# A two-layer diffusion backbone on one core: layer 0's gate and up products by seven quarter products

## The chip, the cores and the metric

The kernel runs on one core of one Trainium2 chip. The metric is the device time of one execution in microseconds (us), as the median of three runs. A core has TensorE for matrix products (PE in the profile, its weight loads PEld), VectorE (DVE), ScalarE (ACT), GpSimd (POOL) and SyncE (SP), which here only issues transfers. Each runs its own list of instructions in order, and they wait for each other by semaphores.

## What is computed

Tokens stand in columns: 512 latent tokens (NX) and 256 context tokens, together 768 (T), with 1024 features in 8 tiles (KT) of 128 (P). Layer 0 works on all 768, layer 1's output part and its feed-forward network (FFN) on the 512.

```python
def swiglu(h, w1, w3, w2):
    return (jax.nn.silu(h @ w1) * (h @ w3)) @ w2

for l in range(DEPTH):                # DEPTH = 2
    mod_x = (sc @ ada_w[l] + ada_b[l])[:, None, :]
    sh1x, sc1x, g1x, sh2x, sc2x, g2x = jnp.split(mod_x, 6, axis=-1)
...
    x = x + g1x * ox
    x = x + g2x * swiglu(modulate(rms_norm(x, norm2_g[l]), sh2x, sc2x), ffn_w1[l], ffn_w3[l], ffn_w2[l])
return rms_norm(x, final_g)
```

The context tokens take the same steps in layer 0 with a conditioning of their own (`mod_c`). The hidden width is 2816, 22 tiles (FT) of 128. Every product is made to about fp32 accuracy from two parts of each factor: a high part (the value in the format fp32r) and a low part (what is left), as high x high + high x low + low x high, three instructions of TensorE for each 128x128 weight tile.

## The kernel before

The work is one list of weight blocks, `BLOCKS`, of 128 output rows each: 19 blocks `proj` of layer 0, then attention and a gated linear scan, 8 blocks `out`, the FFN of layer 0 in 3 groups of hidden tiles (`GROUPS`: all `w1` and `w3` blocks of a group, then 8 blocks `w2`), the same for layer 1. SyncE loads a block of weights into a ring of three (`raw`), ScalarE makes the high part (`high`, L938), GpSimd the low part (L902), TensorE multiplies (`block_products`, L2365: 8 input tiles x 3 x two column parts of 512 and 256 or 258).

The input of a product is x times gain and scale, without the root mean square: `scaled_out` (L1549) multiplies the result by 1/rms (`rs`), and the shift goes through as two further columns, whose product is added as a bias. TensorE so starts the FFN of either layer without waiting for the mean of squares.

Layer 1's FFN, from its fourth hidden tile on (`PLAIN` = 3 tiles go the plain way), makes `w1` and `w3` of a hidden tile together: the 2x2 block product (w1, w3 rows; input halves) x (input halves; token halves) is done by seven quarter products instead of eight (`product`, L2890; a `unit` is one hidden tile). For that the token inputs are made whole (scaled by 1/rms and shifted), four sums of token quarters (T1 to T4) and for each unit four sums of weight quarters (S1 to S4) are formed and split into high and low parts. VectorE forms three of the weight sums and their low parts, GpSimd the fourth and the low parts of the others; ScalarE makes high parts, copies four products out of PSUM and applies silu. In each instruction such a product has half of the tokens as columns.

`late_modulation` (L1501) computes the 80 tiles of the conditioning vector that are needed later on VectorE, one or two products of 128x1024 for each, from weights that SyncE loads (`adr`). Before, 16 tiles of it are made during layer 0's `proj` blocks, 8 behind the `out` blocks and 56 behind the first blocks of layer 0's FFN, one each.

Of the kernel before, what the change touches and what calls it, by code (L numbers as in the profile page):

```python
# [22 lines left out]
P = 128  # L23
D = 1024
# [8 lines left out]
GROUPS = [[(0, 8), (8, 7), (15, 7)], [(0, 3), (3, 5), (8, 5), (13, 4), (17, 5)]]  # L33
PLAIN = 3
CH = 64
# [11 lines left out]
LATE_OUT = [1, 2, 1, 2, 1, 1]  # L47
N_LATE0 = sum(LATE_AT)
N_SHIFT2 = N_LATE0 + 8
N_GATE2 = N_SHIFT2 + 8  # L50

# [38 lines left out]
def blocks_of_the_stream():  # L90

    out = [dict(kind="proj", layer=0, m=m, nk=KT, tok=T) for m in range(19)]
    out += [dict(kind="out", layer=0, m=m, nk=KT, tok=T) for m in range(KT)]

    def ffn(layer, tok):
        for g, (h0, nh) in enumerate(GROUPS[layer]):
            for i in range(nh):
                out.append(dict(kind="w1", layer=layer, g=g, i=i, h=h0 + i, nk=KT, tok=tok))
                out.append(dict(kind="w3", layer=layer, g=g, i=i, h=h0 + i, nk=KT, tok=tok))
# [3 lines left out]
    ffn(0, T)  # L103

    out += [dict(kind="proj", layer=1, m=m, nk=KT, tok=T if m < 2 else NX) for m in range(10)]
    out += [dict(kind="out", layer=1, m=m, nk=KT, tok=NX) for m in range(KT)]
    ffn(1, NX)
    return out
# [3 lines left out]
NB = len(BLOCKS)  # L112
# [3 lines left out]
N1 = FIRST[("w1", 1)] + 2 * PLAIN  # L116
NW2 = len(GROUPS[1]) * KT
KH = KT // 2
HN = NX // 2


def pairs_of_weights():

    out = []
    unit = 0
    for g, (h0, nh) in enumerate(GROUPS[1]):
        for h in range(max(h0, PLAIN), h0 + nh):
            out.append(dict(kind="unit", g=g, h=h, n=unit, i=h - h0, first=h == max(h0, PLAIN), last=h == h0 + nh - 1))
            unit += 1
# [5 lines left out]
PAIRS = pairs_of_weights()  # L135
SUMS = ["S1", "S2", "S4"]
HI_PLACE = {"A11": 0, "A12": 1, "S2": 2, "S3": 3, "S1": 4, "A22": 5, "S4": 6}
HI_ORDER = ["A11", "S3", "S1", "S2", "A12", "S4", "A22"]
LO_ORDER = ["sum S3", "A11", "S3", "A12", "A22"]
FORM = {"B11": 0, "B21": 1, "B22": 2, "T1": 3, "T2": 4, "T3": 5, "T4": 6}  # L140
# [3 lines left out]
LAST_UNIT = [h0 + nh - PLAIN - 1 for h0, nh in GROUPS[1]]  # L144


def weight_of(kind, layer, **at):

    return next(n for n, b in enumerate(BLOCKS) if b["kind"] == kind and b["layer"] == layer
                and all(b[k] == v for k, v in at.items()))  # L150


def high_before(j):

    return sum(7 if p["kind"] == "unit" else 2 for p in PAIRS[:j])


def products_in_order():

    out = [(p["n"], x) for p in PAIRS if p["kind"] == "unit" for x in (1, 7, 6, 2, 5, 4, 3)]  # L160
    return {product: i for i, product in enumerate(out)}


PRODUCT_AT = products_in_order()


def low_before(j):

    return sum(len(LO_ORDER) if p["kind"] == "unit" else 2 for p in PAIRS[:j])

# [67 lines left out]
def build(nc, x_in, params, consts, masks, gkw_in, ada, adat, crow, weights, out):  # L238
    ctx = ExitStack()
    with ctx:  # L240
# [13 lines left out]
        def take(nbytes):  # L254
# [34 lines left out]
        rs = at("rs", [P, T], take(TILE))  # L289
# [5 lines left out]
        E = take(11 * TILE)  # L295
# [2778 lines left out]
```

## Time and profile before

| | |
|---|---|
| median of three runs | 1565.41 us (1564.6 to 1565.69) |
| the profiled execution | 1566.63 us, span of its trace 1564.8 us |
| TensorE busy | 1522.8 us, 97% of the span |
| VectorE, ScalarE, GpSimd busy | 884.1, 618.3, 572.9 us |
| layer 0's FFN | 405.5 to 964.2 us |
| layer 1's FFN | 1202 us to the end |

An engine's busy time counts the intervals in which it executes something. Matrix products overlap: one is listed with its whole latency, so that the rate has to be taken from the start of many in a row. "Idle before" is the time in which an engine had nothing to do ahead of an instruction, with what ended it behind the arrow.

### The profile page before, as it was taken

How to read it: one execution, taken by the hardware profiler on the slowest of the kernel's cores; microseconds unless marked ns; L12 is line 12 of the kernel's file. 1: busy time of each engine (PE TensorE's matmuls, PEld its weight loads, DVE VectorE, ACT ScalarE, POOL GpSimd, SP SyncE). 2: the span in 40 equal slices, each digit the busy share in tenths (PEclk: the TensorE clock that was granted, in tenths of full speed). 3: DMA queues.
4: the chain of work that ended last, by engine and by line, in shares of the span. 5: the costliest groups of instructions: out<-in, count | busy, mean ns of one | idle time of the engine just before them, and what ended most of it. 6: DMA issues, size and time to landing. Idle time of an engine off the chain costs nothing.

```text
span 1564.8 us, 25514 instructions
## 1 busy us (share of the span) xinstructions
PE 1522.8 (97%) x10533; PEld 1258.7 (80%) x10533; DVE 884.1 (56%) x1398; ACT 618.3 (40%) x944; POOL 572.9 (37%) x316
## 2 busy tenths in 40 slices
PE   6999999899999999999999999999999999999997
PEld 3888864478888888888888888865568899989896
DVE  5898777668456634333333233666724863636454
ACT  5744235563422211221122234335454553636354
POOL 0030036413233232332222223346554564646562
PEclk9999999999999999999999999999999999999999
DMA  9532110052333333333333221210003232322322
GB/s 376 219 119 70 45 38 1 3 197 100 108 111 131 131 112 135 118 124 135 137 133 128 74 78 58 82 41 1 1 28 105 79 131 91 113 91 95 121 83 80
DMA packets 46914, 157.51 MB, mean 101 GB/s; under 512 B 5040, under 2 KB 9520, under 8 KB 45264
## 3 DMA queue, kind: packets, MB, share of 16 engines
q1 hardware_dynamic: 46368, 155.69, 28.5%
q8 instruction: 84, 1.38, 0.4%
q0 software_dynamic: 432, 0.20, 0.1%
q14 instruction: 30, 0.25, 0.0%
HBM read 153.90 MB, written 2.10 MB: 100 GB/s over the span
## 4 chain that ended last, share of the span: by engine, by line
PE 84%; DVE 5%; issue 2%; ACT 1%; POOL 1%; DMA 0%; DVEq 0%; POOLq 0%
PE psum L2365 51%; PE psum L2890 12%; PE psum L2916 7%; PE psum L2613 3%; PE psum L2581 2%; PE psum L2512 1%; PE psum L2410 1%; DVE mx L1654 1%; PE psum L2587 1%; DVE osb L1758 1%; PE psum L2585 1%; PE psum L2583 1%; PE psum L2629 1%; PE psum L2441 1%; POOL acc L845 1%
## 5 line engine op out<-in xcount | busy, mean ns | idle before, releaser
L2365 PE MATMUL psum<-act,whi 128*128 128x512 f32 (+2 forms) x2560 | 556.5, 337 | 0.0
L902 POOL TENSOR_TENSOR wlo<-raw,whi 128x1024 fp32r<-128x1024 f32 (+1 forms) x100 | 242.8, 2429 | 600.7 <-ACT whi L938 600.7
L2365 PEld LDWEIGHTS psum<-act,whi 128*128 128x128 f32 x2560 | 394.5, 189 | 55.4 <-issue 1.8
L2365 PE MATMUL psum<-act,wlo 128*128 128x512 f32 (+2 forms) x1280 | 331.0, 335 | 0.0
L2365 PEld LDWEIGHTS psum<-act,wlo 128*128 128x128 f32 x1280 | 200.1, 189 | 26.8
L938 ACT ACTIVATE whi<-raw 128x1024 fp32r<-128x1024 f32 (+1 forms) x118 | 123.0, 1043 | 206.5 <-DMA raw<-weights_dram 206.1
L1501 DVE SCALAR_TENSOR_TENSOR product<-adr,cb 128x1024 f32<-128x1024 f32 x128 | 177.6, 1419 | 6.4 <-DMA adr<-adat_dram 3.4
L1549 DVE SCALAR_TENSOR_TENSOR tmps<-psum,rs 128x512 f32<-128x512 f32 (+1 forms) x100 | 49.4, 536 | 183.9 <-PE psum L2365 183.8
L2890 PE MATMUL psum<-fhi,fwhi 128*128 128x256 f32 x532 | 149.9, 282 | 0.8 <-ACT xT L1320 0.6
L2890 PE MATMUL psum<-flo,fwhi 128*128 128x256 f32 x532 | 149.5, 281 | 0.0
L1997 DVE SCALAR_TENSOR_TENSOR xT<-psum,mod,xT 128x512 f32<-128x512 f32 x72 | 42.5, 628 | 141.9 <-PE psum L2365 141.9
L1654 DVE TENSOR_REDUCE mx<-psum 128x4 f32<-128x1024 f32 (+2 forms) x68 | 78.8, 1159 | 50.1 <-PE psum L2512 38.6
L2890 PEld LDWEIGHTS psum<-fhi,fwhi 128*128 128x128 f32 x532 | 100.1, 188 | 1.5 <-ACT xT L1320 0.8
L2890 PEld LDWEIGHTS psum<-flo,fwhi 128*128 128x128 f32 x532 | 100.2, 188 | 0.1
L845 POOL TENSOR_TENSOR acc<-acc,probT 128x768 f32<-128x768 f32 (+2 forms) x46 | 88.9, 1932 | 21.0 <-ACT probT L1177 15.8
L1177 ACT ACTIVATE probT<-psum 128x1024 f32<-128x1024 f32 (+2 forms) x80 | 67.4, 850 | 66.5 <-PE psum L2587 47.2
L2365 PE MATMUL psum<-gh,wlo 128*128 128x512 f32 x352 | 91.2, 341 | 0.0
L2365 PE MATMUL psum<-gh,whi 128*128 128x512 f32 x352 | 91.1, 340 | 0.0
L2365 PE MATMUL psum<-gl,whi 128*128 128x512 f32 x352 | 89.6, 335 | 0.0
L874 POOL TENSOR_TENSOR fwlo<-fraw,fwhi 128x512 fp32r<-128x512 f32 x57 | 72.9, 1297 | 37.5 <-ACT fwhi L1306 37.5
L880 POOL TENSOR_TENSOR fwlo<-fraw,w2hi 128x640 fp32r<-128x640 f32 (+2 forms) x40 | 62.0, 1568 | 66.0 <-ACT w2hi L1316 66.0
L2613 PE MATMUL psum<-probT,vtok 128*64 128x512 f32 (+2 forms) x320 | 73.0, 536 | 1.1 <-DVE osb L1743 0.7
(271 smaller groups left out, 2522.9 us busy)
## 6 DMA issues: line engine op xcount, KB each, us to landing
raw<-weights_dram SPq DMA_DIRECT2D x118, 512.0 KB, 3.8
adr<-adat_dram SPq DMA_DIRECT2D x80, 512.0 KB, 4.9
fraw<-weights_dram SPq DMA_DIRECT2D x38, 512.0 KB, 3.5
ada_w<-ada_dram SPq DMA_DIRECT2D x8, 1024.0 KB, 14.0
fraw<-weights_dram SPq DMA_DIRECT2D x24, 320.0 KB, 2.8
xT<-x_in_dram SPq DMA_DIRECT2D x3, 1024.0 KB, 16.9
xT<-x_in_dram SPq DMA_DIRECT2D x2, 1536.0 KB, 7.9
cb<-crow_dram SPq DMA_DIRECT2D x2, 1024.0 KB, 9.8
```

What stands on the lines that cost most here:

```text
L845: nc.gpsimd.tensor_tensor(acc[L][:, :, qa:qb], so_far, probT[L][:, t % NPT, :, qa:qb], ALU.add) \
L874: nc.gpsimd.tensor_tensor(low_piece(j, x), weight_piece(j, x), high_piece(j, x).bitcast(F32), ALU.subtract) \
L880: nc.gpsimd.tensor_tensor(fwlo[j % 3][w][:, 0:cols], fraw[j % 3][w][:, 0:cols], w2hi[j % 2][w][:, 0:cols].bitcast(F32), ALU.subtract).then ...
L902: nc.gpsimd.tensor_tensor(wlo[:, s, 0:w], raw[:, s, 0:w], whi[:, s, 0:w].bitcast(F32), ALU.subtract).then_inc(sem("s_lo"), 1)
L938: A(whi[:, s, 0:w], stage[:, :] if n == RING else raw[:, s, 0:w], ACT.Copy).then_inc(sem("s_hi"), 1)
L1177: A(probT[L][:, t % NPT, :, qa:qb], scored[t % 2][:, :, qa:qb], ACT.Exp, scale=SCALE) \
L1501: STT(out=products[t % 2][:, :], in0=w, scalar=1.0, in1=cb[:, c, :], op0=ALU.mult, op1=ALU.mult, accum_out=mod[:, layer, d, c:c + 1]).then ...
L1654: V.reduce_max(mx[:, i % 3, piece["slot"], rows_, :].rearrange("p q g -> p g q"), s_, AX.X) .then_inc(sem("a_mx"), 1)
L2365: last = MM(out_[:, o:o + t1 - t0], w_, a_[:, t0:t1], start=k == order[0] and j == 0, stop=k == order[-1] and j == 2)
L2613: last = MM(bank(6)[r, qa:qb], vtok[L][:, kt, r], probT[L][:, t % NPT, g, qa:qb], start=a == 0, stop=a == len(u["steps"]) - 1, skip_group_ ...
L2890: last = MM(unit_bank(n, x), w_[:, k * P:k * P + P], a_, start=x in (1, 7, 2) and k == 0 and i == 0, stop=k == KH - 1 and i == 2, skip_gro ...
L2916: last = MM(w2_bank(b), w_, a_, start=k == 0 and i == 0, stop=k == nk - 1 and i == 2)
```

## The change

- Layer 0's FFN goes the same way as layer 1's: 3 plain hidden tiles and 19 units of seven quarter products, with 384 columns each (half of 768), by one code for both layers (`ffn(L)`). Both layers have six groups of 3 or 4 hidden tiles. Each group ends with 8 `w2` blocks whose results VectorE adds into x.
- The last three blocks of both `out` projections (`SPLIT` = 5) are made by token halves in the order of `END`; the mean of squares of the first half of the tokens is taken while the second half's last block runs. Token inputs are then made whole: VectorE multiplies by 1/rms (`token_scaled`), ScalarE applies scale and shift and makes the high part (`token_input`), GpSimd the low part (`token_rest`). The first plain tile is multiplied by token halves, input tile by input tile as these arrive.
- The late tiles of the modulation are moved: 9 go behind the first five `out` blocks, 3 between the split ones, 52 into the pairs of layer 0's FFN, two or three for each unit. From the 26th to the 48th they share one buffer, after that two.
- In layer 0's FFN tables of cosines and sines are overwritten and are loaded again behind it.

```diff
-GROUPS = [[(0, 8), (8, 7), (15, 7)], [(0, 3), (3, 5), (8, 5), (13, 4), (17, 5)]]
+GROUPS = [[(0, 3), (3, 4), (7, 4), (11, 4), (15, 3), (18, 4)], [(0, 3), (3, 4), (7, 4), (11, 3), (14, 4), (18, 4)]]
 PLAIN = 3
+TOKENS = [T, NX]
+HALF = [T // 2, NX // 2]
...
-LATE_OUT = [1, 2, 1, 2, 1, 1]
+LATE_OUT = [1, 2, 2, 2, 2]
...
+SPLIT = 5
...
+ORDER = (1, 7, 6, 2, 5, 4, 3)
...
+PIECES = {"plain": ["A11", "A12", "A21", "A22"], "unit": ["A11", "S3", "S2", "A12", "S1", "A22", "S4"], "w2": [0, 1]}
+LOWS = {"plain": ["A11", "A12", "A21", "A22"], "unit": ["sum S3", "A11", "S3", "A12", "A22"], "w2": [0, 1]}
...
             def load_late(i):
-                if i >= AT_RING:
-                    sp.wait_ge(sem("s_atd"), late_sums(i - AT_RING + 1))
-                sp.dma_start(adr[:, i % AT_RING, :], adat[i, :, :]).then_inc(sem(f"s_at{i % AT_RING}"), 16)
+                if i < LATE_RING:
+                    if i >= AT_RING:
+                        sp.wait_ge(sem("s_atd"), late_sums(i - AT_RING + 1))
+                    place = adr[i % AT_RING]
+                elif i < N_BOTH:
+                    sp.wait_ge(sem("s_atd"), late_sums(i))
+                    place = adr_late[0]
+                else:
+                    sp.wait_ge(sem("s_atd"), late_sums(max(N_BOTH, i - 1)))
+                    place = adr_late[i % 2]
...
+            def token_rest(L, h, k):
+                pool.wait_ge(*token_high(L, h, k))
+                x = token_form(h, k)
+                nc.gpsimd.tensor_tensor(form_low(L, x, k % KH), bf[L][h][:, k, :], form_high(L, x, k % KH).bitcast(F32),
+                                        ALU.subtract).then_inc(sem("f_lo"), 1)
...
+            def token_input(L, h, k):
+
+                act.wait_ge(*token_z(L, h, k))
+                if (h, k) == (0, 0):
+                    act.wait_ge(sem("s_modA"), 3 + 2 * L)
+                    act.wait_ge(sem("s_mod"), 7 + 2 * L)
+                row = bf[L][h][:, k, :]
+                for a, e, c in token_parts(L, h):
+                    r_ = row[:, a - HALF[L] * h:e - HALF[L] * h]
+                    last = A(r_, r_, ACT.Identity, scale=modA[:, 2 * L + 1, k, c:c + 1], bias=mod[:, L, 24 + k, c:c + 1])
+                last.then_inc(sem("f_h"), 1)
+                act.wait_ge(*token_h(L, h, k))
+                A(form_high(L, token_form(h, k), k % KH), row, ACT.Copy).then_inc(sem("f_h"), 1)
...
             def late_modulation(i):
 
                 layer, d = LATE[i]
-                w = adr[:, i % AT_RING, :]
                 dve.wait_ge(sem(f"s_at{i % AT_RING}"), 16 * (i // AT_RING + 1))
                 if i == 0 or i == N_LATE0:
                     dve.wait_ge(sem("s_cb"), 2 if i else 1)
                 for t in range(late_sums(i), late_sums(i + 1)):
                     c = t - late_sums(i)
-                    if t >= 2:
-                        dve.wait_ge(sem("s_atd"), t - 1)
-                    STT(out=products[t % 2][:, :], in0=w, scalar=1.0, in1=cb[:, c, :], op0=ALU.mult, op1=ALU.mult,
+                    if i < LATE_RING:
+                        w, product = adr[i % AT_RING][:, :], products[t % 2][:, :]
+                        if t >= 2:
+                            dve.wait_ge(sem("s_atd"), t - 1)
+                    elif i < N_BOTH:
+                        w, product = adr_late[0][:, :], products[1][:, :]
+                        dve.wait_ge(sem("s_atd"), t)
+                    else:
+                        w = product = adr_late[i % 2][:, :]
+                    STT(out=product, in0=w, scalar=1.0, in1=cb[:, c, :], op0=ALU.mult, op1=ALU.mult,
                         accum_out=mod[:, layer, d, c:c + 1]).then_inc(sem("s_atd"), 1)
...
+            def token_scaled(L, h, k):
+
+                dve.wait_ge(sem("e_rs"), 2 * L + h + 1)
+                if (L, h, k) == (0, 0, 0):
+                    dve.wait_ge(sem("s_atd"), late_sums(LATE_RING))
+                TT(bf[L][h][:, k, :], xT[:, k, halves(L, h)], bank(h)[:, 0:HALF[L]], ALU.mult).then_inc(sem("f_z"), 1)
...
+            def end_of_output(L):
+
+                first = FIRST[("out", L)] + SPLIT
+                for h, i in END:
+                    n = first + i
+                    s = n % RING
+                    pe.wait_ge(sem("s_hi"), n + 1)
+                    pe.wait_ge(sem("s_lo"), n + 1)
+                    if (h, i) == (1, 1):
+                        pe.wait_ge(*ev(first - 1))
+                    for k in range(KT):
+                        hi_, lo_ = [act_tile("out", L, k, low)[:, halves(L, h)] for low in range(2)]
+                        wh_, wl_ = whi[:, s, k * P:k * P + P], wlo[:, s, k * P:k * P + P]
+                        for j, (w_, a_) in enumerate(((wh_, hi_), (wh_, lo_), (wl_, hi_))):
+                            last = MM(end_bank(L, h, i), w_, a_, start=k == 0 and j == 0, stop=k == KT - 1 and j == 2)
+                    last.then_inc(end_acc(L, h, i)[0], 1)
+                    if (h, i) == (1, 1):
+                        pe.wait_ge(*ev(first - 2))
+                        end_mean(L, 0, 0)
+                        end_mean(L, 0, 1)
...
+            def first_plain_tile(L):
+
+                for h in range(2):
+                    for k in range(KT):
+                        if (h, k) == (0, 4):
+                            end_mean(L, 1, 0)
+                            end_mean(L, 1, 1)
+                        pe.wait_ge(*token_high(L, h, k))
+                        pe.wait_ge(*token_low(L, h, k))
+                        x = token_form(h, k)
+                        fh_, fl_ = form_high(L, x, k % KH), form_low(L, x, k % KH)
+                        for w in range(2):
+                            wh_, wl_ = plain_piece(L, 0, w, k)
+                            for i, (w_, a_) in enumerate(((wh_, fh_), (wh_, fl_), (wl_, fh_))):
+                                last = MM(plain_out(L, 0, w, h), w_, a_, start=k == 0 and i == 0, stop=k == KT - 1 and i == 2)
+                    last.then_inc(sem("f_blk"), 1)
+
```

TensorE where layer 0's output projection (`act0*` x `whi`, `wlo`) ends and its FFN begins. Before, the mean of squares (`tmps` x ones in `con`) stands in the middle of the first FFN block:

```order
L2365 MATMUL psum<-act13_82,whi_52 128x512
L2365 MATMUL psum<-act13_82,whi_52 128x258
L2365 MATMUL psum<-act12_81,wlo_51 128x512
L2365 MATMUL psum<-act12_81,wlo_51 128x258
L2453 MATMUL psum<-tmps_147,con_53 128x512
L2453 MATMUL psum<-tmps_147,con_53 128x256
L2365 MATMUL psum<-act12_81,whi_52 128x512
L2365 MATMUL psum<-act12_81,whi_52 128x258
L2365 MATMUL psum<-act13_82,whi_52 128x512
L2365 MATMUL psum<-act13_82,whi_52 128x258
```

After, the end of the last half block and the first plain tile, which reads high and low parts of the whole token inputs (`bhi`, `blo`); the mean of the first half (L2799, L2802) now stands ahead of this half block, that of the second half behind the fourth input tile:

```order
L2818 MATMUL psum<-act02_77,whi_52 128x384
L2818 MATMUL psum<-act03_78,whi_52 128x384
L2818 MATMUL psum<-act02_77,wlo_51 128x384
L3290 MATMUL psum<-bhi0_83,fhi00_101 128x384
L3290 MATMUL psum<-blo0_85,fhi00_101 128x384
L3290 MATMUL psum<-bhi0_83,flow0_0_0_220 128x384
L3290 MATMUL psum<-bhi0_83,fhi02_103 128x384
L3290 MATMUL psum<-blo0_85,fhi02_103 128x384
L3290 MATMUL psum<-bhi0_83,flow0_0_1_222 128x384
```

Every FFN row now has a 384-column input that ScalarE and GpSimd must have made from the mean, where before 512 and 258 columns of an input without it were read.

ScalarE at the same place, before (a square, a weight's high part, the root of the mean, then the first silu):

```order
L952 ACTIVATE tmps_147<-xT_49 128x768
L938 ACTIVATE whi_52<-raw_50 128x1024
L957 ACT_TABLE_LOAD
L960 ACTIVATE rs_71<-psum,epsc_58 128x768
L962 ACTIVATE rs_71<-rs_71 128x768
L1422 ACT_TABLE_LOAD
L1422 ACTIVATE tmps_147<-tmps_147,bsm_72 128x512
L1422 ACTIVATE tmps_147<-tmps_147,bsm_72 128x256
```

After, the root for the second half of the tokens and the first of its eight input tiles (`bf01` is scaled and shifted, `bhi0` is its high part):

```order
L1618 ACTIVATE psum<-psum,epsc_58 128x384
L1620 ACTIVATE psum<-psum 128x384
L1568 ACTIVATE bf01_94<-bf01_94,mod_61,modA_62 128x128
L1568 ACTIVATE bf01_94<-bf01_94,mod_61,modA_62 128x256
L1571 ACTIVATE bhi0_83<-bf01_94 128x384
```

Each input tile of that half is three rows on ScalarE (256 and 128 columns have different conditioning), 24 rows for the eight tiles; the first half has two rows for each.

VectorE for one hidden tile of layer 0, before (two blocks evacuated, silu times up, the low part):

```order
L1549 SCALAR_TENSOR_TENSOR tmps_147<-psum,rs_71 128x512
L1549 SCALAR_TENSOR_TENSOR tmps_147<-psum,rs_71 128x256
L1550 TENSOR_SCALAR bsm_72<-psum 128x2
L1501 SCALAR_TENSOR_TENSOR product0_73,mod_61<-adr_146,cb_145 128x1024
L1501 SCALAR_TENSOR_TENSOR product1_74,mod_61<-adr_146,cb_145 128x1024
L1549 SCALAR_TENSOR_TENSOR tmps_147<-psum,rs_71 128x512
L1549 SCALAR_TENSOR_TENSOR tmps_147<-psum,rs_71 128x256
L1550 TENSOR_SCALAR bsm_72<-psum 128x2
L2226 SCALAR_TENSOR_TENSOR tmps_147<-tmps_147,bsm_72 128x512
L2226 SCALAR_TENSOR_TENSOR tmps_147<-tmps_147,bsm_72 128x256
L2231 TENSOR_TENSOR gl0_84<-tmps_147,gh0_83 128x768
```

After, from the third weight sum of one unit to the last quarter of it:

```order
L2414 TENSOR_TENSOR psum<-fraw0_9_0_255,psum 128x512
L1831 SCALAR_TENSOR_TENSOR product1_74,mod_61<-adr_late0_594,cb_590 128x1024 x2
L2426 TENSOR_TENSOR sumlow02_121<-psum,fhi04_105 128x512
L2433 TENSOR_TENSOR staged00_127<-staged00_127,psum 128x384
L1831 SCALAR_TENSOR_TENSOR product1_74,mod_61<-adr_late0_594,cb_590 128x1024 x2
L2426 TENSOR_TENSOR sumlow03_122<-psum,fhi06_107 128x512
L2438 TENSOR_TENSOR staged01_128<-staged00_127,staged01_128 128x384
L2442 TENSOR_TENSOR psum<-staged01_128,psum 128x384
L2447 TENSOR_TENSOR psum<-psum,staged00_127 128x384
L2426 TENSOR_TENSOR sumlow00_119<-psum,fhi00_101 128x512
L2452 TENSOR_TENSOR psum<-psum,staged01_128 128x384
```

The four products of the modulation now stand among the sums and the quarters that TensorE waits for, and read the same buffer `adr_late0` one tile after the other.

## Rows read from the trace of the kernel before

**Rows 1.** The page: busy time by engine, and the chain that ended last.

```profile
PE 1522.8 (97%) x10533; PEld 1258.7 (80%) x10533; DVE 884.1 (56%) x1398; ACT 618.3 (40%) x944; POOL 572.9 (37%) x316
PE 84%; DVE 5%; issue 2%; ACT 1%; POOL 1%; DMA 0%; DVEq 0%; POOLq 0%
```

**Rows 2.** The chain in order of time: start, duration, what.

```profile
404.04 1.42 PE psum L2453 x4
405.47 558.76 PE psum L2365 x3168
...
1157.37 44.87 PE psum L2365 x192
...
1337.54 49.57 PE psum L2890 x420
```

**Rows 3.** Layer 0's FFN, five units: us, PE, PEld, DVE, ACT, POOL, clock, DMA, GB/s.

```profile
674.00:964.23 290.23, 290.23 (x1647) 253.25 (x1645) 106.98 (x203) 73.36 (x95) 84.39 (x37) 1.00 0.32 111
...
1337.54:1387.11 49.57, 49.57 (x422) 49.57 (x421) 28.82 (x53) 28.84 (x63) 29.41 (x23) 1.00 0.27 89
```

**Rows 4.** TensorE's timeline at the start of layer 1's FFN (idle before in brackets).

```profile
1202.07 0.40 PE L2365 MATMUL psum<-actc,whi 128*128 128x256 f32 x2
...
1206.18 1.10 PE L2453 MATMUL psum<-tmps,con 128*128 128x512 f32 x2 [0.35 <-DVE tmps L1526]
1216.38 0.71 PE L2365 MATMUL psum<-actc,whi 128*128 128x256 f32 x4 [1.20 <-DVE bsm L1550]
...
1258.93 0.36 PE L2890 MATMUL psum<-fhi,fwhi 128*128 128x256 f32 x1
```

**Rows 5.** ScalarE's groups by shape, 1200 to 1270 us: busy us, mean ns.

```profile
L1271 ACT ACTIVATE forms<-forms,mod,modA 128x512 f32<-128x512 f32 x8 | 5.8, 803 | 0.8 <-DVE forms L2003 0.8
...
L1306 ACT ACTIVATE fwhi<-fraw 128x512 fp32r<-128x512 f32 x8 | 5.0, 634 | 8.1 <-POOL fraw L866 4.2 <-PE psum L2916 3.9
L1316 ACT ACTIVATE w2hi<-fraw 128x384 fp32r<-128x384 f32 x8 | 3.7, 512 | 5.2 <-PE psum L2916 5.2
...
L1320 ACT ACTIVATE xT<-psum 128x256 f32<-128x256 f32 x4 | 1.5, 378 | 0.6 <-PE psum L2890 0.6
...
L960 ACT ACTIVATE rs<-psum,epsc 128x512 f32<-128x512 f32 x1 | 0.7, 689 | 0.0
```

**Rows 6.** ScalarE's groups by shape, 404 to 1000 us.

```profile
L1422 ACT ACTIVATE tmps<-tmps,bsm 128x512 f32<-128x512 f32 x22 | 16.0, 726 | 97.8 <-DVE bsm L1550 97.8
L1422 ACT ACTIVATE tmps<-tmps,bsm 128x256 f32<-128x256 f32 x22 | 10.9, 493 | 0.0
```

**Rows 7.** Durations of the modulation's products on VectorE (ns, min/median/max).

```profile
L1501 DVE SCALAR_TENSOR_TENSOR product<-adr,cb x128: 1208/1218/3423, 44.2 to 875.2; 128x1024 f32<-128x1024 f32 x128
```

**Rows 8.** GpSimd's low parts of 512 columns and of `w2` weights (ns, min/median/max).

```profile
L874 POOL TENSOR_TENSOR fwlo<-fraw,fwhi x57: 1280/1294/1319, 1258.7 to 1516.4; 128x512 fp32r<-128x512 f32 x57
L880 POOL TENSOR_TENSOR fwlo<-fraw,w2hi x40: 1010/1566/2801, 1234.6 to 1545.2; 128x640 fp32r<-128x640 f32 x24, 128x384 fp32r<-128x384 f32 x8, 128x512 fp32r<-128x512 f32 x8
```

**Rows 9.** The timeline of VectorE and GpSimd around one product of the modulation.

```profile
422.17 2.62 POOL L902 TENSOR_TENSOR wlo<-raw,whi 128x1024 fp32r<-128x1024 f32 x1 [5.86 <-ACT whi L938]
...
422.47 3.42 DVE L1501 SCALAR_TENSOR_TENSOR product<-adr,cb 128x1024 f32<-128x1024 f32 x1
```

**Rows 10.** VectorE's groups by shape in the units, 1265 to 1530 us.

```profile
L2056 DVE TENSOR_TENSOR wsumlo<-psum,fwhi 128x512 fp32r<-128x512 f32 x54 | 36.8, 686 | 25.0 <-ACT fwhi L1306 24.9
...
L2047 DVE TENSOR_TENSOR psum<-psum,fraw 128x512 f32<-128x512 f32 x17 | 11.9, 699 | 0.6
...
L2076 DVE TENSOR_TENSOR psum<-psum,xT 128x256 f32<-128x256 f32 x10 | 4.3, 433 | 1.4 <-DVE psum L2071 0.5
```

**Rows 11.** Other shapes on VectorE, 404 to 1000 us.

```profile
L2231 DVE TENSOR_TENSOR gl<-tmps,gh 128x768 fp32r<-128x768 f32 x22 | 21.1, 959 | 21.6 <-ACT gh L1426 21.6
...
L1997 DVE SCALAR_TENSOR_TENSOR xT<-psum,mod,xT 128x512 f32<-128x512 f32 x24 | 18.0, 751 | 107.9 <-PE psum L2365 107.9
...
L1997 DVE SCALAR_TENSOR_TENSOR xT<-psum,mod,xT 128x256 f32<-128x256 f32 x24 | 11.4, 475 | 0.0
```

**Rows 12.** Transfers: from issue to landing of `adr` (us, min/median/max).

```profile
DMA to landing us min/median/max: 3.3/4.9/14.9
```

**Rows 13.** The page: issues of unit weights, and their median us to landing.

```profile
fraw<-weights_dram SPq DMA_DIRECT2D x38, 512.0 KB, 3.5
```

More of the change, by code:

```diff
@@ L115, with is_split, pairs_of_weights @@
     FIRST.setdefault((_b["kind"], _b["layer"]), _n)
-N1 = FIRST[("w1", 1)] + 2 * PLAIN
-NW2 = len(GROUPS[1]) * KT
 KH = KT // 2
[L119 to L126, printed above, removed]
+NU = FT - PLAIN
+NW2 = [KT * len(groups) for groups in GROUPS]
+SPLIT = 5
+def is_split(n):
+    return BLOCKS[n]["kind"] == "out" and BLOCKS[n]["m"] >= SPLIT
+def pairs_of_weights(layer):
+    out = [dict(kind="plain", t=t, h=t, g=0, i=t) for t in range(PLAIN)]
+    n = 0
+    for g, (h0, nh) in enumerate(GROUPS[layer]):
         for h in range(max(h0, PLAIN), h0 + nh):
-            out.append(dict(kind="unit", g=g, h=h, n=unit, i=h - h0, first=h == max(h0, PLAIN), last=h == h0 + nh - 1))
-            unit += 1
+            out.append(dict(kind="unit", g=g, h=h, n=n, i=h - h0))
+            n += 1
         for m in range(0, KT, 2):
@@ new lines, with raw_slot @@
+PRODUCT_AT = counted((L, n, x) for L in range(2) for n in range(NU) for x in ORDER)
+SUM_AT = counted((L, n, x) for L in range(2) for n in range(NU) for x in SUMS)
+SUM_LOW_AT = counted((L, n, x) for L in range(2) for n in range(NU) for x in SUM_LOWS)
+QUARTER_AT = counted((L, n, x) for L in range(2) for n in list(range(-PLAIN, 0)) + list(range(NU))
+                     for x in (["plain"] if n < 0 else QUARTERS))
+def raw_slot(layer, j):
+    if j < PLAIN:
+        return j % 2
+    if layer == 0 and j >= LAST_PAIRS:
+        return 2 if j < LAST_PAIRS + 2 else 0
+    return (j - 2) % 3
@@ new lines, in raw_signal, with loads_in_order, high_places @@
+def raw_signal(layer, j, w):
+    last = layer == 0 and j >= LAST_PAIRS
+    return ([2, 1, 0, 2][j - LAST_PAIRS] if last else raw_slot(layer, j)), w
+def loads_in_order():
+    count, out = {}, {}
+    for L in range(2):
+        for j in range(len(PAIRS[L])):
+            for w in range(2):
+                s = raw_signal(L, j, w)
+                count[s] = count.get(s, 0) + 16
+                out[L, j, w] = count[s]
+    return out
+LOADED_AT = loads_in_order()
+def high_places():
+    place, earlier = {}, {}
+    for L, ring in enumerate((8, 10)):
+        user, used, i = {}, {}, 0
+        for j, p in enumerate(PAIRS[L]):
+            for x in PIECES[p["kind"]]:
+                if L == 0 and j >= LAST_PAIRS:
+                    c = min(range(4), key=lambda a: used[a])
+                else:
+                    c = i % ring
+                place[L, j, x], earlier[L, j, x] = c, user.get(c)
+                user[c], used[c] = (j, x), i
+                i += 1
+    return place, earlier
@@ L147, in weight_of, with late_in_pairs @@
+HIGH_PLACE, HIGH_EARLIER = high_places()
+def late_in_pairs():
+    out, i = [], len(LATE) - N_LATE_FFN
+    for p in PAIRS[0]:
+        if p["kind"] == "plain":
+            n = [1, 2, 1][p["t"]]
+        elif p["kind"] == "unit":
+            n = 2 if i < N_BOTH else 3
+        else:
+            n = int(p["m"] in (2, 4))
+        n = min(n, len(LATE) - i)
+        out.append(range(i, i + n))
+        i += n
+    return out
+LATE_IN = late_in_pairs()
 def weight_of(kind, layer, **at):
-    return next(n for n, b in enumerate(BLOCKS) if b["kind"] == kind and b["layer"] == layer
+    return next(n for n, b in enumerate(WEIGHTS) if b["kind"] == kind and b["layer"] == layer
@@ L893, in _ @@
+            for n in range(NSTREAM):
                 if n == FIRST[("out", 0)] + 2:
@@ L917, in _ @@
                         queries_scaled(i)
[L918 to L919 removed]
+            ffn_lows(1)
         @block.scalar
```

1402 lines of the change are left out of this document (820 added, 582 removed).

## The prediction

> **What bounds the kernel now.** First the page: TensorE is busy for 97% of the span, VectorE for 56%, and the chain that ended last is TensorE for 84% [rows 1]. The chain in order of time then shows layer 0's FFN as one piece: 3168 products in 558.76 us without a wait, with 1.42 us of mean of squares ahead of it [rows 2]. The windows say the same of its later part and of the units of layer 1: TensorE busy throughout at a granted clock of 1.00, VectorE 107 of 290 us, GpSimd 84 [rows 3]. So in this stage only the number of products, their columns and new waits count. The start of layer 1's FFN is the one place in question where TensorE waits [rows 4].
>
> **What a product costs.** 192 products of 512 columns took 44.87 us, 233.7 ns each, and 420 products of 256 columns in the units took 49.57 us, 118.0 ns each [rows 2]. A product of 384 columns is in no row. Linearly between them it is 175.9 ns; in proportion from 512 it is 175.3, from 256 177.0, the two bounds. Check: 1584 x 233.7 + 1584 x 118.0 = 557.1 us against 558.76 in the row, whose 258 columns explain the rest.
>
> **A, the products saved.** Before, w1 and w3 of layer 0 are 44 blocks x 24 = 1056 pairs (512 + 256 columns) at 351.7 ns and a little for the shift's columns: 372.5 us. After, 3 plain tiles are 288 products of 384 columns, 50.7 us, and 19 units x 84 = 1596 products 280.7 us; with the 0.3% by which my check was short that is 332.4. **A = -40.1 us** (-38 at 177.0 ns, -41 at 175.3). A unit takes 14.8 us for what took 16.9. The w2 blocks have the same columns, cut otherwise.
>
> The Trainium skill ("TensorE: Matmul & The Clock Gate", section on the back-to-back issue gap) gives columns/2.4 GHz + 2.5 ns: 162.5 ns for 384 columns, under the 175.9 that the rows give, and 37.8 us saved by the units. I keep the rows.
>
> **B, the start of layer 0's FFN.** Before, the input needed no mean, and the root was due only at the evacuation; the cost was 1.42 us [rows 2]. After, every product waits for a token input made behind the mean. I lay the chain out from t0, where the first halves of the three split blocks are done. TensorE makes a half block (24 x 0.176 = 4.2), the first mean (1.42) and the last half block. The root on ScalarE is two steps of about 0.55 and 0.5 (512 columns take 0.69 [rows 5]), VectorE's scaling 0.5 more, so ScalarE starts on inputs at about 7.6. An input of 384 columns costs it an Identity of about 0.6 (0.80 for 512) and a copy of 0.51 [rows 5], 1.2 with the gap; in the second half the Identity is in two pieces and the sum about 1.4 (256 columns alone take 0.38 [rows 5]). ScalarE then has 8 x 1.2 + two squares 1.0 + root 1.1 + scaling 0.5 + 8 x 1.4 + a weight's high part 0.6 = 24, and is done at 31.5. GpSimd's low part (1.29 for 512 [rows 8], about 1.0 for 384) and the last six products (1.06) follow: 33.6. TensorE's own work with one mean is 4.2 + 1.4 + 4.2 + 96 x 0.176 = 26.8. **B = +7**, of which the second mean (1.42) is part of the wait. Lower bound 1.4, only the second mean; upper bound 14, if each input costs ScalarE 0.4 more (16 x 0.4), as its L1422 of 512 and 256 columns do by 0.1 each over the copies [rows 5, 6] and semaphores may add.
>
> **C, the start of layer 1's FFN.** Before, from 1202.07 to 1258.93 TensorE took 56.9 us [rows 4] for 16.8 of half blocks, 34.1 of three plain tiles (144 x 233.7 and the shift) and 0.95 of mean: 5.0 of waits, 0.9 more behind it, with the mean 6.9. After, the same chain with 256 columns: inputs of 0.95 each (Identity about 0.5 and copy 0.38 [rows 5]) end at about t0 + 24.7, for 17.1 of own work; with 1.1 for the forms of the first unit 8.8. **C = +2** (-3 if 0.6 an input, +7 if 1.3).
>
> **D, VectorE in the units.** The modulation's tiles stood behind blocks in which VectorE was busy for 107 of 290 us [rows 3]; now up to two tiles for both conditionings stand in one unit. Its load is 3 sums and 3 low parts at 0.69 (4.1), five quarter additions of 384 at about 0.56 (256 take 0.43) [rows 10], the low part of 768 at 0.96 [rows 11], and four modulation products at 1.22 [rows 7] plus a gap, 5.2. That is 13.1 of 14.8 us and fits. But these tiles share one buffer: the load of the second starts when the first is used up and takes 3.3 to 4.9 us [rows 12], while VectorE, in order, stands before it with the low parts and quarters of this unit behind it, for which TensorE and ScalarE wait. The period is then 2.6 (first tile) + 3.7 + 2.6 + 6.7 (what else can't be done ahead) + 0.2 = 15.8, 1.0 over. A product beside a GpSimd operation took 3.42 instead of 1.22 us [rows 7, 9]; one such meeting every other unit is another 1.0. Six units have two such tiles, 2 x 6 = 12; about 3.6 us of delay (under two quarter products of 12 x 0.176 = 2.1) is taken up by buffers in each of the two groups concerned, 7 in all. **D = +5.** The nine units with three single tiles have 12 us of work and fit. Lower bound 0, if the loads land while VectorE does other work; upper 14, if the buffers take up nothing and the singles lose a little.
>
> **E, the rest.** Six groups instead of three: 24 more w2 blocks' additions on VectorE (0.75 + 0.48 each [rows 11], 7 to 8 us of VectorE for a block of 8.4 by its products), three more seams, and w2 low parts on GpSimd, 1.57 with a maximum of 2.80 [rows 8]. The weights' loads of 512 KB land in 3.5 us [rows 13], hidden as in layer 1. The tables loaded again have a projection ahead of them. **E = +2.5** (0 to 4).
>
> Sum: -40.1 + 7 + 2 + 5 + 2.5 = -23.6. The profiled execution took 1566.63 (span 1564.8), 1.2 over the median: 1565.4 - 23.6 = **1542**.
>
> **Rivals.** *1, nearly all is hidden* (B 1.4, C 0, D 0, E 1): -37.7, 1528. For it, layer 1's units run without a wait [rows 2, 3]; against it, B is a chain with no other work to cover it.
>
> *2, the additions are at their upper ends* (B 14, C 7, D 14, E 2.5): -2.6, 1563. It needs ScalarE to be dearer at both starts; the spread of its rows speaks against it.
>
> *3, slower: VectorE and GpSimd shut each other out in the units.* The meeting in [rows 9] shows the product lasting until the GpSimd operation ends and then its own time. If each of the five GpSimd operations of 1.29 us in a unit [rows 8] held VectorE up in full, a unit with four products would need 13.1 + 6.5 = 19.6 us against 14.8, and one with three singles 17.0: 4.8 x 6 + 2.2 x 9 = 49 us in place of D's 5, 1586. It decides from (23.6 + 5)/15 = 1.9 us a unit. Against it: of 128 products the median is 1.218 and the minimum 1.208 [rows 7], though GpSimd was busy for 84 of 290 us [rows 3], and the units of layer 1, with VectorE and GpSimd busy for 29 of 50 us each [rows 3], lose nothing.
>
> The Trainium skill ("SBUF — State Buffer", section on who interferes with whom) states this rule: an instruction of VectorE with two inputs in SBUF and one of GpSimd exclude each other for the whole of whichever started first. By that rule the trace's 3.42 agrees, and it would mean rival 3 if they met at every operation.
>
> *4, the change saves less by its rate*: 384 columns at 177 ns, or with more gap at the switch of quarters; 2 to 5 us, 1544 to 1547. It is inside the range.
>
> **How the numbers follow.** Chances: the forecast with rival 4 0.72 (its own range 1534 to 1552), rival 1 0.10, rival 2 0.09, rival 3 and milder forms of it 0.09. The range takes in rival 1 and most of rival 2's way: 1528 to 1558. About 0.2%, 3 us, is what a measurement of this kernel can tell from no change. Faster: 0.72 + 0.10 + 0.05 of rival 2 = 0.87; same 0.04, the rest of rival 2; slower 0.09.
>
> **What would show it.** A: in the chain, products of 384 columns at 176 ns, a unit 14.8 us, layer 0's FFN 558.8 - 40.1 = 519 us long without waits, some 532 with them. B: in TensorE's timeline of the first plain tile, waits for ScalarE's `bhi` and GpSimd's `blo`, about 7 in all. C: the same at layer 1. D: idle time of TensorE in the second group of units, traced to VectorE that waits for the transfer of `adr_late`. Rival 3: modulation products and weight sums with medians far over 1.22 and 0.70, and units of 17 us or more throughout. The prediction is wrong if units without a modulation tile also run over 14.8 us, or if TensorE waits at the seams of groups by more than some tenths.

## The result and the profile after

The changed kernel takes 1554.99 us (median of 4 runs, 1552.96 to 1556.73) against 1565.01 us before, ratio 0.9936 (95% interval 0.9919 to 0.9953). It is faster by 10.0 us where the prediction had 23.6. Its profiled execution has a span of 1553.8 us, 11.0 less than before.

The page of the changed kernel: busy time by engine, and the chain that ended last, which answers to [rows 1].

```profile
PE 1489.6 (96%) x10378; PEld 1271.7 (82%) x10378; DVE 998.7 (64%) x1480; ACT 699.8 (45%) x1211; POOL 661.8 (43%) x449
PE 63%; DVE 13%; issue 6%; ACT 5%; DMA 3%; POOL 2%; DVEq 0%; SPq 0%; ACTq 0%; POOLq 0%
```

TensorE is busy 33 us less, but only 11 come out at the end; its share of the chain falls from 84% to 63%, and VectorE and a transfer have come in. The chain in order of time says where: start, duration, what.

```profile
397.00 1.25 DVE product L1831 x2
...
479.17 4.92 DMA adr_late<-adat_dram
484.12 1.25 DVE product L1831 x2
...
534.21 4.49 DMA adr_late<-adat_dram
538.72 1.25 DVE product L1831 x2
...
684.19 58.70 PE psum L3332 x336
742.90 33.57 PE psum L3359 x192
```

From 684 us on, four units take 58.7 us without a wait, as [rows 2] had it for the old products. Ahead of that the chain runs through the modulation's products and the loads into `adr_late`, one behind the other. TensorE's timeline shows where it stood (start, duration, idle before in brackets).

```profile
403.08 0.42 PE L3290 MATMUL psum<-bhi,fhi 128*128 128x384 f32 x1 [3.39 <-ACT bhi L1571]
...
468.29 1.03 PE L3359 MATMUL psum<-gated,fhi 128*128 128x512 f32 x4 [2.74 <-DVE gated L2393]
...
536.72 0.45 PE L3332 MATMUL psum<-bhi,fhi 128*128 128x384 f32 x1 [0.93 <-ACT staged L1593]
544.57 0.44 PE L3332 MATMUL psum<-thi,fhi 128*128 128x384 f32 x1 [1.28 <-ACT staged L1593]
...
945.44 1.53 PE L2853 MATMUL psum<-nextsq,con 128*128 128x512 f32 x4 [1.93 <-DVE nextsq L1856]
```

The releaser named last is ScalarE, at a copy out of PSUM. But ScalarE waits there itself for a quarter that VectorE adds (its silu at 535.28 stood idle 3.46 us behind VectorE's sum L2433). VectorE's timeline of that unit gives the cause (its short reads of the accumulator behind each product are left out):

```profile
529.43 0.69 DVE L2414 TENSOR_TENSOR psum<-fraw,psum 128x512 f32<-128x512 f32 x1
530.03 1.91 DVE L1831 SCALAR_TENSOR_TENSOR product<-adr_late,cb 128x1024 f32<-128x1024 f32 x1
531.98 2.19 DVE L1831 SCALAR_TENSOR_TENSOR product<-adr_late,cb 128x1024 f32<-128x1024 f32 x1
534.10 0.68 DVE L2426 TENSOR_TENSOR sumlow<-psum,fhi 128x512 fp32r<-128x512 f32 x1
534.71 0.54 DVE L2433 TENSOR_TENSOR staged<-staged,psum 128x384 f32<-128x384 f32 x1
538.72 1.23 DVE L1831 SCALAR_TENSOR_TENSOR product<-adr_late,cb 128x1024 f32<-128x1024 f32 x1 [3.48 <-DMA adr_late<-adat_dram]
539.99 1.23 DVE L1831 SCALAR_TENSOR_TENSOR product<-adr_late,cb 128x1024 f32<-128x1024 f32 x1
541.14 0.69 DVE L2426 TENSOR_TENSOR sumlow<-psum,fhi 128x512 fp32r<-128x512 f32 x1
541.75 1.05 DVE L2438 TENSOR_TENSOR staged<-staged,staged 128x384 f32<-128x384 f32 x1
542.72 0.55 DVE L2442 TENSOR_TENSOR psum<-staged,psum 128x384 f32<-128x384 f32 x1
```

VectorE stands 3.48 us before the second tile with the low part and the quarters behind it. The first tile's two products took 1.91 and 2.19 us beside GpSimd, where [rows 7] had 1.22. This unit, the third of its group, takes 17.0 us. The four units of the group take 14.8, 15.8, 17.0 and 16.2 us, those of the next group 14.7, 15.6, 16.9 and 14.7, where only the first two have two tiles for both conditionings: the first unit of a group loses nothing, the delay comes out behind it. Against [rows 3], the four units from 684.03 to 742.74 us at full clock, and a piece of the stall's wake at half clock (us, then PE, PEld, DVE, ACT, POOL, clock, DMA, GB/s):

```profile
470.00:472.00 2.00, 2.00 (x7) 1.71 (x7) 1.22 (x3) 0.00 (x0) 0.66 (x1) 0.50 0.33 98
684.03:742.74 58.71, 58.71 (x339) 58.61 (x338) 43.19 (x66) 25.76 (x49) 23.71 (x18) 1.00 0.47 161
```

### The profile page after: what moved, and what is told of

The parts are those of the page before. It is cut to its first block, busy times and chain, and to the rows that moved or that the text cites. A ratio compares the mean times of both kernels' runs of the same rounds, so it can differ in the third digit from the quotient of the medians.

```text
span 1553.8 us, 26593 instructions
## 1 busy us (share of the span) xinstructions
PE 1489.6 (96%) x10378; PEld 1271.7 (82%) x10378; DVE 998.7 (64%) x1480; ACT 699.8 (45%) x1211; POOL 661.8 (43%) x449
## 4 chain that ended last, share of the span: by engine, by line
PE 63%; DVE 13%; issue 6%; ACT 5%; DMA 3%; POOL 2%; DVEq 0%; SPq 0%; ACTq 0%; POOLq 0%
PE psum L3332 23%; PE psum L3359 16%; PE psum L2745 9%; PE psum L3013 3%; DMA adr_late<-adat_dram 3%; DVE product L1831 3%; PE psum L2981 1%; PE psum L3304 1%; ACT bf L1568 1%; ACT fhi L1553 1%; PE psum L2912 1%; DVE psum L2414 1%; PE psum L2818 1%; DVE mx L1986 1%; POOL fraw L1118 1%
## 5 line engine op out<-in xcount | busy, mean ns | idle before, releaser
L1132 POOL TENSOR_TENSOR flow<-fraw,fhi 128x512 fp32r<-128x512 f32 x176 | 245.6, 1419 | 78.7 <-ACT fhi L1553 72.3
L1553 ACT ACTIVATE fhi<-fraw 128x512 fp32r<-128x512 f32 (+1 forms) x272 | 163.8, 614 | 212.6 <-POOL fraw L1118 114.3
L3359 PE MATMUL psum<-gated,fhi 128*128 128x512 f32 (+1 forms) x1032 | 255.0, 356 | 2.7 <-DVE gated L2393 2.7
L2745 PE MATMUL psum<-act,whi 128*128 128x512 f32 (+1 forms) x1008 | 215.5, 332 | 0.0
L3332 PE MATMUL psum<-thi,fhi 128*128 128x384 f32 (+1 forms) x608 | 188.9, 311 | 7.4 <-ACT staged L1593 7.4
L3359 PEld LDWEIGHTS psum<-gated,fhi 128*128 128x128 f32 x1032 | 170.1, 189 | 31.5 <-DVE gated L2393 3.1
L3332 PE MATMUL psum<-tlo,fhi 128*128 128x384 f32 (+1 forms) x608 | 187.9, 309 | 0.0
L2745 PEld LDWEIGHTS psum<-act,whi 128*128 128x128 f32 x1008 | 154.0, 189 | 20.4 <-issue 1.8
L3359 PE MATMUL psum<-gated,flow 128*128 128x512 f32 (+1 forms) x516 | 155.0, 356 | 0.0
L3332 PE MATMUL psum<-bhi,fhi 128*128 128x384 f32 (+1 forms) x456 | 141.1, 310 | 4.2 <-ACT staged L1593 3.4
L1593 ACT ACTIVATE staged<-psum 128x384 f32<-128x384 f32 (+1 forms) x152 | 66.2, 435 | 76.5 <-PE psum L3332 65.2
L1096 POOL TENSOR_TENSOR acc<-acc,probT 128x768 f32<-128x768 f32 (+2 forms) x46 | 88.8, 1930 | 21.0 <-ACT probT L1442 15.8
## 6 DMA issues: line engine op xcount, KB each, us to landing
ada_w<-ada_dram SPq DMA_DIRECT2D x8, 1024.0 KB, 12.8
```

What stands on the lines that cost most here:

```text
L1096: nc.gpsimd.tensor_tensor(acc[L][:, :, qa:qb], so_far, probT[L][:, t % NPT, :, qa:qb], ALU.add) \
L1132: nc.gpsimd.tensor_tensor(low_piece(L, j, x), weight_piece(L, j, x), high_piece(L, j, x).bitcast(F32), ALU.subtract).then_inc(sem("f_lo"), 1)
L1553: A(high_piece(L, j, x)[:, 0:cols], source, ACT.Copy).then_inc(sem("f_hi"), 1)
L1593: A(staged_part(L, {1: P1_COPY, 7: P7_COPY, 6: U_COPY, 5: V_COPY}[x]), unit_bank(L, n, x), ACT.Copy) \
L2745: last = MM(out_[:, o:o + t1 - t0], w_, a_[:, t0:t1], start=k == order[0] and j == 0, stop=k == order[-1] and j == 2)
L3332: last = MM(unit_bank(L, n, x), w_[:, k * P:k * P + P], a_, start=x in (1, 7, 2) and k == 0 and i == 0, stop=k == KH - 1 and i == 2, skip_ ...
```

## The experiments

Times are medians with the ratio to before and its interval, which is 1.5 to 2.7 us to either side. Smaller differences are read from "stage" times, which are taken from starts in TensorE's timelines, one trace for each kernel. The two traces of the changed kernel (its first and e10) differ by 0.4 us in the first stage below, by 1.7 in the first `w2` blocks, where one has a fall of the clock, and by 0.3 at most in the two groups of units.

**e1, two buffers.** From the 26th modulation tile on the loads alternate between `adr_late0` and `adr_late1`, which held the product's unused output. That goes to 2 KB of bf16 for the first of two products, and over the weights for the second.

```diff
-                elif i < N_BOTH:
-                    sp.wait_ge(sem("s_atd"), late_sums(i))
-                    place = adr_late[0]
                 else:
-                    sp.wait_ge(sem("s_atd"), late_sums(max(N_BOTH, i - 1)))
+                    sp.wait_ge(sem("s_atd"), late_sums(max(LATE_RING, i - 1)))
                     place = adr_late[i % 2]
...
-                        w, product = adr_late[0][:, :], products[1][:, :]
+                        w = adr_late[i % 2][:, :]
+                        product = w if c else scratch[:, :]
```

> The changed kernel, but all modulation tiles from the 25th on alternate between two buffers; the first of a tile's two products writes its unused elements as bf16 to a scratch of 2 KB, the second over the weights. Theory: what was lost beyond the forecast hangs on the one buffer (a tile's load is issued only when the tile before is used up, VectorE waits 3.2 to 3.5 us for it, with the inputs, sums and quarters behind it): 4.4 us at the start of layer 0's FFN, 4.9 at its first w2 blocks, about 7 of the 8.2 in the units with two tiles. Then 1555 - 16 = 1539 us. Rival: VectorE is simply overloaded in these units (its products last 1.9 to 2.2 us beside GpSimd in place of 1.23), and the load lies in time that it lacks anyway; then 1550 us or more.

Measured: 1538.63 us, 0.9840 (0.9826 to 0.9855), 16.4 less than the changed kernel (15 by the two ratios). The same place in the unit before it, the second of the group, VectorE's timeline of e1:

```profile
504.42 2.19 DVE L1831 SCALAR_TENSOR_TENSOR adr_late<-adr_late,cb 128x1024 f32<-128x1024 f32 x1
506.54 0.08 DVE L1831 DVE_READ_ACCUMULATOR adr_late<-adr_late,cb 128x1 f32 x1
506.54 0.68 DVE L2426 TENSOR_TENSOR sumlow<-psum,fhi 128x512 fp32r<-128x512 f32 x1
507.14 0.54 DVE L2433 TENSOR_TENSOR staged<-staged,psum 128x384 f32<-128x384 f32 x1
507.60 1.24 DVE L1831 SCALAR_TENSOR_TENSOR scratch<-adr_late,cb 128x1024 bf16<-128x1024 f32 x1
```

and the windows of the first four units, of the changed kernel and then of e1:

```profile
491.40:555.20 63.80, 60.12 (x337) 58.48 (x338) 48.38 (x73) 26.37 (x53) 32.92 (x20) 1.00 0.34 116
```

```profile
482.30:541.30 59.00, 58.96 (x338) 58.64 (x337) 51.80 (x77) 26.41 (x52) 31.85 (x20) 1.00 0.37 125
```

The products are as slow beside GpSimd as before (2.19), VectorE is busy for 51.8 of 59.0 us, and TensorE loses nothing: the wait for the load was the loss, not VectorE's work. By stage, changed kernel and e1: the third `out` block to the end of the first plain tile 80.7 and 77.5 us, first eight `w2` blocks 30.2 and 25.3, the next four units 63.8 and 59.0, the four of the third group 61.9 and 58.8. That is 16.0 us in all. 1.7 of it is half clock behind the wait at the `w2` blocks, which the trace of e10 does not have.

**e2, no tiles between the split blocks.** The three tiles are moved into the plain ones.

```diff
-LATE_END = 3
+LATE_END = 0
-            n = [1, 2, 1][p["t"]]
+            n = [2, 3, 2][p["t"]]
```

> The changed kernel with its one buffer, but the three modulation tiles between the split output blocks are moved behind them, into the three plain tiles (2, 3, 2 tiles there in place of 1, 2, 1). Theory: these tiles delay VectorE's scaled inputs by 3.4 us and the first mean by 1.0; without them the first plain tile ends about 4 us earlier, 1551 us in all, if the plain tiles hide the three. Rival: ScalarE's 24 us of input work set the end of the first plain tile, and it moves by less than 1 us: 1555.

Measured: 1564.83 us, 1.0006 (0.9997 to 1.0016): as slow as before. The first half of the expectation held, the first plain tile ended 3.2 us earlier. The condition under it did not: seven tiles through one buffer are more than three plain tiles hide. TensorE's timeline of e2 at the first `w2` blocks:

```profile
461.13 0.94 PE L3355 MATMUL psum<-gated,fhi 128*128 128x512 f32 x4 [3.30 <-issue]
...
477.75 1.65 PE L3355 MATMUL psum<-gated,fhi 128*128 128x512 f32 x4 [11.73 <-DVE gated L2393]
```

These waits of 15 us took back all of it, with a stretch of 13.7 us at half clock, of which 5.7 us lie behind the second wait and cost half of their length.

**e3 and e5, ScalarE's order in layer 1.** e3 copies product 7 ahead of the high part of the next unit's S3, in every unit; e5 puts products 1, 7 and 6 ahead of the high parts of S3 and S2, in the first unit of each group. The edit of e5:

```diff
+                    early = L == 1 and unit and p["i"] == 0
+                    if not early:
-                    next_high(L, j, "unit", "S3")
+                        next_high(L, j, "unit", "S3")
                     if unit:
                         product_copied(L, p["n"], 7)
...
                     if unit:
                         product_copied(L, p["n"], 6)
+                    if early:
+                        next_high(L, j, "unit", "S3")
+                        next_high(L, j, "unit", "S2")
```

> The changed kernel, but in layer 1 ScalarE copies product 7 out of PSUM before it makes the high part of the next unit's sum S3, not after. Theory: at the seams of groups this copy stands behind a high part that waits for GpSimd's sum, which waits for VectorE's sums behind the last w2 addition; the five seams' 5.0 us go down to 1 or 2: 1551.5 us. Rival: the sums themselves are late at a seam (their PSUM banks come free with the fifth w2 block), so the next product waits anyway: within 1 us of 1555.

> The changed kernel with its one buffer; in the first unit of each of layer 1's groups ScalarE copies products 1, 7 and 6 before it makes the high parts of the next unit's sums S3 and S2. In e3 the next wait at each seam was again for such a copy (of product 6, 0.4 to 1.2 us), so if ScalarE's order is the cause, the stage from layer 1's output blocks to the end, 403.4 us in the changed kernel and 401.9 in e3, takes about 399 to 400. Rival: behind the copies the sums' low parts are late for the next unit, and the stage stays at 402 or grows. In all 1551 to 1552 against 1555.

Measured: e3 1552.28 us, 0.9930 (0.9914 to 0.9947), e5 1548.93 us, 0.9905 (0.9890 to 0.9919). From layer 1's first `out` block to the end of the program it took 415.1 us in the changed kernel (415.0 in e10), 413.6 in e3 and 409.8 in e5 (the expectation of e5 stops at an earlier point, with the same difference). So e3 won 1.5 us, not the 3 to 4 that it expected. That its time came within 1 us of the 1551.5 forecast is luck: its trace has no fall of the clock in layer 0's FFN, which is another 1.6 at the first `w2` blocks. ScalarE's timelines at one seam, of the changed kernel and of e5:

```profile
1308.03 0.39 ACT L1593 ACTIVATE staged<-psum 128x256 f32<-128x256 f32 x1 [0.41 <-PE psum L3332]
1311.23 0.63 ACT L1553 ACTIVATE fhi<-fraw 128x512 fp32r<-128x512 f32 x1 [2.82 <-POOL fraw L1118]
1311.78 0.36 ACT L1593 ACTIVATE staged<-psum 128x256 f32<-128x256 f32 x1
```

```profile
1307.85 0.39 ACT L1593 ACTIVATE staged<-psum 128x256 f32<-128x256 f32 x1 [0.40 <-PE psum L3338]
1309.27 0.38 ACT L1593 ACTIVATE staged<-psum 128x256 f32<-128x256 f32 x1 [1.03 <-PE psum L3338]
1310.68 0.38 ACT L1593 ACTIVATE staged<-psum 128x256 f32<-128x256 f32 x1 [1.04 <-PE psum L3338]
```

In the first, a copy of a product long done stands behind a high part that waits 2.8 us for GpSimd's sum; in the second, each copy follows its product. This order cost 5.2 us over the five seams.

The kernel before has another order there: product 7 is copied ahead of the high part of S3. ScalarE's timeline of before, in the first unit of layer 1:

```profile
1262.04 0.39 ACT L1320 ACTIVATE xT<-psum 128x256 f32<-128x256 f32 x1 [0.61 <-PE psum L2890]
1264.53 0.63 ACT L1306 ACTIVATE fwhi<-fraw 128x512 fp32r<-128x512 f32 x1 [2.11 <-POOL fraw L866]
```

All of layer 1's units together have one wait of TensorE before, 0.63 us; in the changed kernel their waits add up to 5.8 us, in e5 to 1.5.

**e4, e1 to e3 together** (with e2's seven tiles in the plain part).

> The three edits together. If each theory holds and the gains add up, but for the 4.4 us at the start that the first two share: 1555 - 16 - 3.5 = 1535.5 us. If VectorE's load is the bound in the units: 1547 or more.

Measured: 1542.72 us, 0.9864 (0.9847 to 0.9880), 4.1 more than e1 alone and between the two forecasts. Even with two buffers the first `w2` blocks wait 6 us for VectorE's `gated`, and 5.3 us at half clock follow: here it is VectorE's work that is too dense, by e2's edit and not by the change.

**e6 and e8, the start of layer 0's FFN.** e6 is e1 with the first 128 columns of each token input of the second half scaled and shifted by VectorE, not ScalarE; e8 is e6 with every second low part of the second half on VectorE.

```diff
+            def first_piece(k):
...
+                r_ = bf[0][1][:, k, 0:NX - HALF[0]]
+                TS(out=r_, in0=r_, scalar1=modA[:, 1, k, 0:1], scalar2=mod[:, 0, 24 + k, 0:1], op0=ALU.mult, op1=ALU.add) \
+                    .then_inc(sem("f_z"), 1)
```

> e1 with the first 128 columns of the second half's token inputs in layer 0 scaled and shifted by VectorE, not ScalarE. ScalarE's 1.43 us per input of that half become about 1.0, and TensorE needs 1.05. Theory: the first plain tile is paced by ScalarE; from the first token input to its end it takes 24.2 us in e1 and about 3 less here: 1535.5 against 1538.6 us. Rival: GpSimd's low part (1.0 us, behind the high part) or VectorE's two steps per input pace it as well, and less than 1 us is gained.

> e6 with the low parts of every second token input of layer 0's second half made by VectorE, not GpSimd. In e6 the first plain tile still took 23.3 us and its last waits were for GpSimd's low parts (0.8 and 0.6 us). Theory: GpSimd (1.0 us an input behind ScalarE's 1.0) paces that half now: 1.5 to 2 us less, 1535 against 1536.8. Rival: the tile is short of its inputs at its start (root and scaling, 2 us of wait at the first input of the second half), and this changes less than 0.7 us.

Measured: e6 1536.84 us, 0.9824 (0.9810 to 0.9839), e8 1539.81 us, 0.9842 (0.9826 to 0.9859). The stage to the end of the first plain tile is 77.5 in e1, 76.5 in e6 and 76.5 in e8: ScalarE's pace in the second half was worth 1 us of the 3 expected, GpSimd's nothing. In both runs TensorE still waits 2.0 us at one input, that with which the second half begins, for root, scaling and first input, in TensorE's timeline of e6:

```profile
412.93 0.41 PE L3303 MATMUL psum<-bhi,fhi 128*128 128x384 f32 x1 [1.97 <-ACT bhi L1570]
```

e8 moreover gives 1.9 us back at the first `w2` blocks (27.2 against 25.3), where TensorE waits 1.6 us for VectorE's `gated`.

**e7 and e9, the gains put together.** e7 has the edits of e1, e5 and e6, e9 that of e8 as well.

> The edits of e1, e5 and e6 together: they lie in different stages, so their gains should add up: 1538.6 - 3 (copies) - 3 (pieces) = 1532.5 us; if the rivals of e5 and e6 hold, 1537 to 1539.

> The edits of e1, e5, e6 and e8 together: e7's 1533.7 less what e8 gains, 1532 us if GpSimd paced the second half, 1533 to 1534 if it did not.

Measured: e7 **1533.70 us, 0.9804 (0.9788 to 0.9820)**, the best of all, 21.3 less than the changed kernel; e9 1536.88 us, 0.9825 (0.9810 to 0.9839). The gains of the three stages add up: 16.0, 5.2 and 1.0 us, against 22.0 between the profiled spans of the changed kernel and e7. e8's edit is a loss in either company (3.0 and 3.2 us).

**e10, the changed kernel once more.**

> The changed kernel once more, unchanged, beside e8 and e9 on one chip: 1555 us within 2, which is the spread that short falls of TensorE's clock behind its waits (3.4 us each at half speed in the trace) leave between executions.

Measured: 1554.99 us, 0.9938 (0.9923 to 0.9953), the same median. Its profile had no fall of the clock inside layer 0's FFN, where the first one had two of 3.4 us, and a span of 1550.5 us against 1553.8.

## Why the prediction was wrong

The direction and the range held (1528 to 1558), the size did not, and the forecast's own range, 1534 to 1552, was missed by 3 us. The sign that was named for being wrong came: at layer 1's seams TensorE waits 0.7 to 1.5 us, not some tenths. The difference of the two profiled spans, -11.0 us, stage by stage against the terms:

- **A, -40.1 forecast, -43.3 measured.** 336 products in 58.7 us are 174.7 ns each, not 175.9: 1884 x 0.1747 = 329.2 us against 372.5. Rival 4, a worse rate, did not come. Another 1.0 was an error of the sum: the 0.3% by which the check was short was put down to the 258 columns, which the new products do not have, and yet added to them. The rest of this stage, `w2` blocks above all, took 0.6 less.
- **B, +7 forecast, +12.0 measured.** The stage is 80.7 us; before, the same six blocks, mean and first tile took 68.7 (348.24 to 416.92 us). Of the 12.0, 3.2 are the three modulation tiles between the split blocks, shown by e1 and e2 alike, and belong to D. The other 8.8 are the chain as it was laid out, at its forecast but for 1.8. A fall of the clock at 404 us cost this stage nothing that shows: e10 has none there and takes 81.1. That ScalarE paces the second half was right only in part: e6 took 0.4 us an input away and won 1.0. What makes up the other 0.8 is open.
- **C, +2 forecast, +2.6 measured.** Layer 1's first unit starts 104.2 us after its first `out` block (1138.72 to 1242.93) against 101.6.
- **D, +5 forecast, about 16 measured: the step that failed,** and outside its own bounds of 0 to 14. The mechanism was named as it is: one buffer, a load issued when the tile before is used up, VectorE in order. It was costed "in the units" alone, though the list of the change puts tiles in other places as well. Two of them lost time: between the split blocks (3.2 us, ahead of all scaled inputs), and around the first `w2` blocks (4.9 us, of which 2.7 are the wait for `gated` and 1.7 the half clock behind it). In the units themselves 7.9 were lost where 5 were forecast. Of the 2 us of delay put down to each of six units, 12 in all, the buffers took up 4, not 7: nothing is lost in the first unit of a group, and up to 2.3 in the ones behind it. Products lengthened by GpSimd came in five of the six, not in every other one. e1 recovers 16.0 us over all these places with the same work on VectorE.
- **E, +2.5 forecast, +7.1 measured.** "Three more seams" were in it, at no more than some tenths each. In layer 1 the stretch from the first unit to the end is 5.0 us longer, and e5, which wins 5.2 there, shows why: with its order at the seams the stretch takes 305.6 us, against 305.9 before with one seam fewer. So it is not the number of seams but the order of ScalarE at each of them, which the common code for both layers had changed and the prediction did not look at. How much of this is the order of GpSimd and VectorE ahead of it was not tested. At the end of layer 0's FFN the mean waits 1.9 us for VectorE's squares and comes 2.0 us later than before, counted from the last `w2` block; no run tested this.
- The stretch ahead of the `out` blocks is 1.7 us shorter, which is one fall of the clock of 3.4 us that only the profile of before has, at 221 us of its span.

Sum: -43.3 - 0.6 + 12.0 + 2.6 + 12.8 (the rest of D) + 7.1 - 1.7 = -11.1, against -11.0.

Rival 3, that VectorE and GpSimd shut each other out, is half true: the meetings happen and cost 1.7 us of VectorE's time in a unit like the one above, but in e1 they cost TensorE nothing, and behind the two-tile units, units with a single's product of up to 2.31 us keep to 14.6 or 14.7 us. So they do not decide. (Its price was also summed wrongly: three singles with five full meetings are 12 + 6.5 = 18.5 us, not 17.0.) The Trainium skill ("SBUF — State Buffer", section on who interferes with whom) has one engine blocked until the other's instruction ends; the 2.19 beside 1.23 agrees, at most one GpSimd operation of 1.29 us more.

## What to carry to other kernels

When work with its own loads is moved into a busy stage, cost it in every place where the order puts it, and ask for each load which instruction frees its buffer. Here one buffer turned a hidden 3.5 us load into a wait of an in-order engine, and all that was queued behind it came late. Where a group of units ends, look at each engine's first instruction of the next group: one that prepares the unit after next must not stand ahead of one that frees what TensorE needs now. When code is shared between two stages, compare the order of each engine in the stage that was not to change. And the same tiles spread or bunched differ by 10 us (e2).

## What the runs showed of the hardware

- Products of 384 columns in a row take 174.7 ns, below the line between 233.7 (512) and 118.0 (256) by 1.2.
- Behind a wait of some microseconds TensorE's granted clock can fall to half, 1.2 GHz: for 3.4 us behind waits of 3.4 and 2.7 (changed kernel, about 404 and 469 us), and for 3.4 us behind one of only 1.9 (e1, at 930 us). In e2 it fell during the wait of 11.7 us and stayed down for 5.7 us behind it. It is not certain: e10 had waits of 3.3 and 2.9 us at the same two places and no fall. A fall costs half of its length where TensorE is the bound, and nothing that shows where it waits anyway (the first of the two). That may be part of the 4 us over which the runs of one kernel spread.
- A product of VectorE that writes bf16 in place of fp32 takes nearly as long (median 1249 against 1225 ns in e1).
